# Transposes for the dense stage of main tiles 2 and 3: by DMA instead of by TensorE

### Which function is being tuned?

```python
def merge_and_finish(h, oa, ob, za, zb, ga, gb, p, w_o_win, w_o_band, w_out, g_ple, w_ple_gate, w_ple):
    branch_a = (oa * jax.nn.silu(za)) @ w_o_win
    branch_b = (ob * jax.nn.silu(zb)) @ w_o_band
    h = h + (jax.nn.sigmoid(ga) * branch_a + jax.nn.sigmoid(gb) * branch_b) @ w_out
    gate = jax.nn.sigmoid(rms_norm(h, g_ple) @ w_ple_gate)
    return h + gate * (p @ w_ple)

def prompt_layer(h, p, lw):
    ...
    qa, ka, va, za, qb, kb, vb, zb, ga, gb = project(h, g_in, w_in, g_q_win, g_k_win, g_q_band, g_k_band)
    ...
    oa = band_attention(...)   # own chunk and 2 before, 8 heads on 2 kv heads
    ob = band_attention(...)   # own chunk and 8 before, 8 heads
    out = merge_and_finish(h, oa, ob, za, zb, ga, gb, p, w_o_win, w_o_band, w_out, g_ple, w_ple_gate, w_ple)
```

### What does the change do?

Stage Z asks a new flag, `dmaZ`, which holds for main tiles from 2 on, where it asked `dmaT`, which holds from 4 on. `dmaT` still decides how `q` and `k` are transposed, and its own new form says the same as the old. The scheduler lays its orders from the new list of operations.

```diff
@@ -466,7 +466,8 @@
     tiles.append(dict(kind="sample", vt=SB + 4, x=xs, xT=xsT, p=psT))
     for li, t in enumerate(tiles):
         t["li"] = li
-        t["dmaT"] = t["kind"] == "main" and 4 <= t["n"] < NT
+        t["dmaT"] = t["kind"] == "main" and t["n"] >= 4
+        t["dmaZ"] = t["kind"] == "main" and t["n"] >= 2
 
     cumb = [0.0]
 
@@ -887,7 +888,7 @@
         MB = [["mbuf_0"], ["mbuf_1"]]
         def transposes8(src, sres):
             for hf in range(2):
-                if t["dmaT"]:
+                if t["dmaZ"]:
                     dmaT(actT[:, hf * 512:(hf + 1) * 512], src[:, hf * 512:(hf + 1) * 512], sres[hf],
                          ["actT_a" if hf == 0 else "actT_b"])
                     continue
```

### What does the profiler show before the change?

How to read it: one execution, slowest core, us unless ns; L and a number is a source line. 1 busy time by engine, 2 the same in 40 slices (tenths; PEclk the granted TensorE clock), 3 DMA queues, 4 the chain that set the end, 5 groups by cost and what they waited for, 6 DMA issues and landing times.

```text
span 1202.8 us, 22087 instructions; the slowest of 8 cores (1197.3 to 1202.8 us)
## 1 busy us (share of the span) xinstructions
PE 1148.1 (95%) x8113; PEld 567.5 (47%) x8265; DVE 719.0 (60%) x1667; ACT 647.0 (54%) x993; POOL 469.7 (39%) x514
## 2 busy tenths in 40 slices
PE   5799999999999999999999999999999999999895
PEld 2445554544444444444444444444444444444452
DVE  2665757465656555665665556656665557666743
ACT  2576555555554555565555555555555555655451
POOL 3742323433444334434443334334433344453530
PEclk9899999999999999999999999999999999999997
DMA  9999422233343343333433333334434334344473
GB/s 183 207 178 171 75 64 53 69 66 68 83 83 75 81 83 75 69 63 83 87 74 79 86 79 76 61 73 85 79 78 82 79 79 87 74 91 101 101 90 95
DMA packets 170476, 107.10 MB, mean 89 GB/s; under 512 B 149056, under 2 KB 154304, under 8 KB 167904
## 3 DMA queue, kind: packets, MB, share of 16 engines
q1 hardware_dynamic: 152832, 71.56, 25.5%
q0 software_dynamic: 17536, 34.12, 18.0%
HBM read 80.83 MB, written 21.50 MB: 85 GB/s over the span
## 4 chain that ended last, share of the span: by engine, by line
PE 91%; DMA 3%; DVE 3%; issue 2%; POOL 1%; ACT 1%; DVEq 0%; ACTq 0%; SPq 0%; POOLq 0%
PE psmm L203 80%; PE pss L203 6%; PE pso L203 5%; DMA xb<-xe 1%; POOL st L190 1%; DMA identb<-ident 1%; DVE qkn L190 0%; DVE st L190 0%; DMA qkn<-ckb 0%; DVE psmm L190 0%; DVE xb L190 0%; DVE ET L190 0%; DVE stq L190 0%; ACT ET L190 0%; DMA actT<-mbuf 0%
## 5 line engine op out<-in xcount | busy, mean ns | idle before, releaser
L203 PE MATMUL psmm<-W_in,xT 128*128 128x512 bf16 (+2 forms) x2729 | 628.8, 370 | 11.7 <-issue 7.7
L203 PEld LDWEIGHTS psmm<-W_in,xT 128*128 128x128 bf16 (+1 forms) x2848 | 251.8, 98 | 249.1 <-issue 13.9
L190 POOL TENSOR_TENSOR st<-st,mhalf 128x8 f32<-128x8 f32 (+1 forms) x174 | 227.4, 1312 | 167.9 <-DVE st L190 164.7
L190 ACT ACTIVATE ET<-pss 128x1024 bf16<-128x1024 f32 (+1 forms) x220 | 221.5, 1007 | 123.0 <-PE pss L203 120.9
L190 ACT ACTIVATE tg<-psmm,st 128x512 bf16<-128x512 f32 x130 | 88.8, 687 | 162.3 <-PE psmm L203 162.3
L190 POOL TENSOR_TENSOR zs<-ont,zs 128x256 bf16<-128x256 f32 (+1 forms) x130 | 88.0, 677 | 205.3 <-DVE ont L190 202.9
L203 PE MATMUL psmm<-W_pg,actT 128*128 128x512 bf16 (+1 forms) x516 | 120.4, 391 | 4.0 <-DVE qkn L190 3.0
L203 PE MATMUL psmm<-W_out,actT 128*128 128x512 bf16 (+1 forms) x521 | 119.2, 384 | 1.5 <-DVE actT L190 0.8
L190 ACT ACTIVATE scr<-psmm 128x512 f32<-128x512 f32 (+1 forms) x137 | 70.5, 517 | 68.7 <-PE psmm L203 49.8
L190 DVE TENSOR_TENSOR ET<-ET,tabAs 128x1024 bf16<-128x1024 bf16 (+1 forms) x66 | 44.8, 679 | 96.8 <-ACT ET L190 95.9
L190 DVE SCALAR_TENSOR_TENSOR psmm<-t1t,psmm 128x512 f32<-128x512 f32 x65 | 42.4, 693 | 94.7 <-PE psmm L203 90.2
(11 more groups left out here) (109 smaller groups left out, 1229.5 us busy)
## 6 DMA issues: line engine op xcount, KB each, us to landing
y<-xb SPq DMA_DIRECT2D x32, 512.0 KB, 2.8
xb<-xm SPq DMA_DIRECT2D x29, 512.0 KB, 3.7
W_in<-w_in POOLq DMA_DIRECT2D x10, 1024.0 KB, 26.9
xT<-xmT POOLq DMA_DIRECT2D x28, 256.0 KB, 3.9
xb<-xe POOLq DMA_DIRECT2D x2, 1536.0 KB, 13.1
pT<-pmT POOLq DMA_DIRECT2D x32, 64.0 KB, 3.0
W_out<-w_out POOLq DMA_DIRECT2D x2, 1024.0 KB, 62.3
W_pg<-w_pg POOLq DMA_DIRECT2D x2, 1024.0 KB, 58.1
```

Source lines behind the costliest of these rows:

```text
L190: inst = getattr(e, method)(*[_res(a_) for a_ in args], **{k_: _res(a_) for k_, a_ in kw.items()})
L203: last = getattr(e, m)(*[_res(a_) for a_ in a], **{k_: _res(a_) for k_, a_ in k.items()})
```

### How long did it take before?

| what | value |
|---|---|
| time, median of 3 (lowest to highest) | 1203.56 us (1203.21 to 1204.15) |
| the profiled execution, its own time | 1204.35 us |
| its span on the slowest core (core 0) | 1202.8 us |
| spans of the eight cores | 1197.3 to 1202.8 us |
| PE busy, share of the span | 1148.1 us, 95% |
| DVE, ACT, POOL busy | 719.0, 647.0, 469.7 us |
| chain that ended last, by engine | PE 91%, DMA 3%, DVE 3%, issue 2% |
| chain that ended last, by line | PE psmm 80%, PE pss 6%, PE pso 5% |

### What did the forecast say?

TensorE was taken to set the time from about 167 to 210 us. Taking off 48 transposes gave 1203.6 - 2.8 = 1200.8 us; with a little for new waits, 1201.0 us, range 1198.3 to 1204.2.

### Did it help?

The kernel needs nearly the same time, 0.23% less.

The kernel takes 1200.95 us after the change against 1203.57 us before (medians of 20 executions each): a ratio of 0.9977, 95% interval 0.9971 to 0.9984, or 2.8 us less (1.9 to 3.5). The ratio leaves out the executions in which one die ran at a lower granted clock, two before and four after, so it is not quite the ratio of the two medians. The profiled execution took 1200.15 us, with spans of 1192.6 to 1198.6 us on the eight cores.

A forecast was written before the change was run, and what follows sets the result against it.

The forecast's parts named there:

- The price of a transpose: On TensorE, about 167 to 210 us: eight transposes cost 0.46 us, so the 48 taken off save 2.8 us.
- The freed copies are worth little by themselves: Six copies off ACT (3.5 us) and six off DVE (2.5 us): little gain by itself, as neither engine is full there.
- Each link of the dense chain gets longer by half a microsecond or somewhat more, and other matmuls fill the time: Tiles 2 and 3: DMA transposes land after 2.4 us against roughly 1.9 on PE; later tiles' input-projection matmuls fill in.
- 1.3% idle of TensorE, before and in the long stretch: PE busy 29.58 and 29.65 of 30 us around the change, 690.87 of 700 us where DMA already transposes: same idle share.
- A little for waits that come new, 0.2 us: New waits on PE take a little of the 2.8 us gain, moving the forecast from 1200.8 to 1201.0 us.
- The way to the slower side, a worse order: New order leaves PE waiting a microsecond at several of six links and the end: 1206 us; over 0.2% slower, chance 0.15.

### Why was the prediction right?

The cause of the 2.8 us is TensorE's own time for the 48 transposes of the two tiles. Between the stores of the second and the sixth main tile, the stretch shortened from 136.46 to 133.45 us on the typical core; TensorE ran 941 matmuls there instead of 989 and was busy 2.88 us less, while its idle time hardly moved (0.81 to 0.68 us). With the 48 transposes run again as extra work beside the DMA transposes, without their copies, the kernel was no longer faster than before (ratio 1.0018): in the 240 us from the second store TensorE got 3.9 us less other work done, 2.8 us for the transposes and 1.1 us in waits that came with the new order. That the measured 1200.95 us lies within 0.1 us of the 1201.0 forecast is luck; the gain itself is known only as 1.9 to 3.5 us.

- **The price of a transpose** was taken as 0.46 us for eight, 2.8 us in all: measured 2.88 us, 60 ns each. The forecast read the time from the first of eight to the next matmul, and not the mean duration in the list, which is 219 ns and would have given 10.5 us: here each starts about 57 ns after the one before, so they overlap. The Trainium skill, in "Perfetto Trace Analysis", Identifying the Most-Contended Engine, calls matmul busy time a poor measure of the distance to the roofline because matmuls are pipelined; that they overlap, these traces show. Its "TensorE: Matmul & The Clock Gate", Part 4: PE-mode transpose, gives about 275 ns for a 128x128 bf16 transpose in one kernel's context, by which 48 would be an estimated 13.2 us; the 2.88 us measured decide.
- **The freed copies are worth little by themselves**: held. With six copies on ScalarE (610 ns each) and six on VectorE (362 ns) put back behind the DMA transposes, TensorE was not idle at all in the 240 us in which they run (on four of six cores), and 3.68 us more other work was done there than before the change, against 3.03 without the copies.
- **Each link of the dense chain gets longer by half a microsecond or somewhat more, and other matmuls fill the time**: the filling held, the size did not. The half microsecond set one landing of 2.4 us against the 1.9 us that TensorE and the two copies took. But a link has two DMA transposes, and the second is issued about 1.3 us after the first (the pair holds the SyncE queue for 2.50 us, one of them for 1.17) and lands 2.5 us later: an estimated 3.8 us from these rows, so a link is about 1.9 us longer. Tile 2, with three links, was finished 6.3 us later and tile 3 15.2 us later, part of it because the scheduler moved their work, and still tile 5 was finished 3.01 us sooner.
- **1.3% idle of TensorE, before and in the long stretch**: misread. The slowest core, from which it was read, lacks 152 matmul records, which show as gaps. Another core of the same execution, with all its records, shows 0.09 us idle in 600. The conclusion stood: TensorE is the limit there, even more plainly.
- **A little for waits that come new, 0.2 us**: in the stretch none came, idle time fell by 0.13 us. Later, 0.4 us were won up to the 28th tile, where two tile periods had been longer than 34.11 us before, and about 0.6 us lost in the last 150 us, a part in which single cores differ by 3 us and more. So -3.0 - 0.4 + 0.6 = -2.8 us; that the last two nearly cancel was luck. Their causes were not tested.
- **The way to the slower side, a worse order**: it did not come true here, but it is real. The kernel with the transposes put back as extra work idled 1.1 us more than the kernel after (1.82 us against 0.68), all of it behind ScalarE's exponentials, with the order that came out for it.

### What carries over to other kernels?

Where one engine is busy without gaps, price what is taken off it by the time to its next instruction, not by the duration in the list, and check that the latency which comes instead is covered: a tile that finishes later cost nothing here, since the engine had other work. Where a scheduler lays the order anew after each edit, compare traces over stretches of equal work; the store of a tile is a mark that the order moves, so count the work up to it. Before idle time is read from a trace, compare the counts of matmuls and weight loads: missing records look like idle time.

### What was not expected of the hardware?

The end of the kernel seems to depend on its order by more than the change was worth. Core 1 before and after, 1110 to 1140 us, and the longest wait in it before:

```profile
1110.00:1140.00 30.00, 26.20 (x198) 12.22 (x197) 24.54 (x54) 14.59 (x23) 17.02 (x18) 0.96 0.40 99
```

```profile
1136.73 5.31 PE L203 MATMUL psmm<-W_pg,actT 128*128 128x512 bf16 x16 [2.99 <-DVE qkn L190]
```

```profile
1110.00:1140.00 30.00, 26.20 (x191) 12.18 (x188) 22.71 (x52) 13.45 (x21) 17.26 (x18) 0.94 0.49 95
```

Both lose 3.8 us of TensorE there, about 3 of them in one wait, and the granted clock falls to the lower of its two levels (1.2 GHz) for part of the stretch: the sixteen gate matmuls behind the wait take 5.31 us. With the twelve copies put back behind the DMA transposes, the order of the last tiles came out so that TensorE idled 0.47 us in that stretch, the clock stayed at 2.4 GHz (1.00), and the same sixteen matmuls ran as two times eight in 1.89 us each:

```profile
1130.20 1.89 PE L203 MATMUL psmm<-W_pg,actT 128*128 128x512 bf16 x8
1132.17 1.89 PE L203 MATMUL psmm<-W_pg,actT 128*128 128x512 bf16 x8
```

This fits the time of that kernel, a ratio of 0.9947 to the kernel before, though the order of its end was not tried by itself.
